# Step-size columns as plain float32 products beside the first tile, and smaller first loads

**Trace summary.** The page is one execution under the profiler, slowest core; times in us unless marked ns, Lnnn a source line. Parts: engine busy times, 40 slices in busy tenths (PEclk is TensorE's granted clock), DMA queues, the critical chain, the costliest instruction groups (busy, mean ns, idle before and its releaser), DMA issues. The chain is left out here.

```text
span 1769.3 us, 29795 instructions
## 1 busy us (share of the span) xinstructions
PE 1721.4 (97%) x11375; PEld 1693.9 (96%) x11375; DVE 1505.8 (85%) x2711; ACT 860.2 (49%) x1278; POOL 552.4 (31%) x420
## 2 busy tenths in 40 slices
PE   7999998999999999999999999899999999999996
PEld 6999998899999999999999999899999999999996
DVE  6747999977677789999999998878888978899887
ACT  5556655444333333357777777433333332333276
POOL 3100220000000012345434444545555644556400
PEclk9999999999999999999999999999999999999998
DMA  4212343253344556799999999999999999999711
GB/s 158 97 60 84 133 142 107 84 185 130 127 139 155 181 183 234 267 318 363 377 357 359 354 354 369 400 391 397 396 396 397 396 398 397 396 396 389 249 61 51
DMA packets 164460, 461.12 MB, mean 261 GB/s; under 512 B 17024, under 2 KB 77376, under 8 KB 161632
## 3 DMA queue, kind: packets, MB, share of 16 engines
q1 hardware_dynamic: 118240, 291.43, 45.6%
q0 software_dynamic: 46080, 167.79, 25.3%
HBM read 404.61 MB, written 54.56 MB: 260 GB/s over the span
## 5 line engine op out<-in xcount | busy, mean ns | idle before, releaser
L171 ACT CAST Rh<-Rw 128x1024 fp32r<-128x1024 f32 x272 | 284.5, 1047 | 344.4 <-DMA Rw<-vn 297.8
L176 DVE TENSOR_TENSOR Rl<-Rw,Rh 128x1024 fp32r<-128x1024 f32 x272 | 332.2, 1222 | 92.8 <-ACT Rh L171 91.8
L1613 POOL DMA_INDIRECT ug<-un,idxU x160 | 240.6, 1504 | 524.3 <-DVE dots L2077 339.4
L1667 PE MATMUL PS<-Hh,Rh 128*128 128x384 f32 x1024 | 344.0, 336 | 10.3 <-DVE Hl L2069 7.2
L1654 PE MATMUL PS<-Xh,Rh 128*128 128x384 f32 x992 | 342.7, 345 | 3.8 <-DVE Rl L176 2.8
L1668 PE MATMUL PS<-Hl,Rh 128*128 128x384 f32 x1024 | 342.8, 335 | 0.0
L1669 PE MATMUL PS<-Hh,Rl 128*128 128x384 f32 x1024 | 342.7, 335 | 0.0
L1655 PE MATMUL PS<-Xl,Rh 128*128 128x384 f32 x992 | 334.2, 337 | 0.0
L1656 PE MATMUL PS<-Xh,Rl 128*128 128x384 f32 x992 | 333.3, 336 | 0.0
L1613 POOL DMA_INDIRECT ug<-vn,idxU x160 | 264.6, 1654 | 215.4 <-DVE yacc L2082 172.4
L1667 PEld LDWEIGHTS PS<-Hh,Rh 128*128 128x128 f32 x1024 | 192.7, 188 | 12.4 <-issue 8.0
(11 more groups left out here) (449 smaller groups left out, 3054.9 us busy)
## 6 DMA issues: line engine op xcount, KB each, us to landing
Rw<-uw SPq DMA_DIRECT2D x144, 512.0 KB, 5.0
Rw<-vn SPq DMA_DIRECT2D x128, 512.0 KB, 13.2
Wr<-wm SPq DMA_DIRECT2D x51, 512.0 KB, 3.3
gates<-stg SPq DMA_DIRECT2D x12, 2048.0 KB, 10.2
acts<-Ab SPq DMA_DIRECT2D x124, 192.0 KB, 5.5
Aq<-acts SPq DMA_DIRECT2D x31, 768.0 KB, 16.6
Gq<-gates SPq DMA_DIRECT2D x30, 768.0 KB, 16.3
L<-acsd SPq DMA_DIRECT2D x4, 1024.0 KB, 7.1
```

Source lines behind the costliest of these rows:

```text
L171: a.copy(self.Rh[:, q, :], self.Rw[:, q, :]).then_inc(self.S("rhi"), 1)
L176: v.tensor_tensor(self.Rl[:, q, :], self.Rw[:, q, :], self.Rh[:, q, :].bitcast(F32), ALU.subtract).then_inc(self.S("rlo"), 1)
L1613: p.indirect_dma_start(out=ug[:, r % 4, :], out_offset=None, in_=un if r < IDC else vn, in_offset=bass.IndirectOffsetOnAxis(ap=idxU[:, r % ...
L1667: pe.matmul(out, Rh[:, q, w], hh, start=(g == 0), stop=False)
```

**Old kernel.**

| | before |
|---|---|
| median of 3 runs | 1769.32 us |
| profiled execution, its span | 1769.3 us |
| TensorE busy | 1721.4 us, 97% |
| VectorE busy | 1505.8 us, 85% |
| ScalarE busy | 860.2 us, 49% |
| TensorE in 0 to 8.63 us | 0.00 us busy |
| TensorE in 23.20 to 60.00 us | 35.03 us busy of 36.80 |

**Reference program.**

```python
xn = rmsnorm(h, norm_mix)                 # h * rsqrt(mean(h^2) + eps) * norm_mix
proj = xn @ w_in
z, xbc, dt, gate, xl = jnp.split(proj, [s1, s2, s3, s4], axis=-1)
dt = jax.nn.softplus(dt + dt_bias)        # 16 heads
xl, lru_buf_new = causal_conv(xl, lru_buf, conv_lru_w, conv_lru_b)
```

**Patch.** The step-size columns are no longer tile 0 of `wm` but an input of their own, `w_dt` (128 x 8 x 16). VectorE multiplies it by norm_mix (`wdg`), and TensorE multiplies it in plain float32 with unsplit h, in four token ranges of 136 that go to four groups of 32 output partitions. These products stand in tile 1, two blocks of h at a time. The split products start with tile 1, whose weights come in two halves, and x comes in four loads of two blocks. The product with ones moves from ahead of tile 2 into it, behind its fifth block. What hung on tile counts (small operations on step sizes) moves one tile later in the loops' numbering.

```diff
-        load(0)
-        for q, r in enumerate((slice(0, 2), slice(2, 4), slice(4, ND))):
+        sp.dma_start(Wr[:, 1, 0:4, :], wm[0, :, 0:4, :]).then_inc(S("lw_in"), 16)
+        sp.dma_start(h[:, 0:2, :], x[:, 0:2, :]).then_inc(S("x_in0"), 16)
+        sp.dma_start(wdr[:, :, :], w_dt).then_inc(S("dtm"), 16)
+        sp.dma_start(Wr[:, 1, 4:ND, :], wm[0, :, 4:ND, :]).then_inc(S("wf1"), 16)
+        for q in range(1, 4):
+            r = slice(2 * q, 2 * q + 2)
             sp.dma_start(h[:, r, :], x[:, r, :]).then_inc(S("x_in%d" % q), 16)
-        load(1)
...
+        def head_steps(k):
+            pe.wait_ge(S("x_in%d" % (k // 2)), 16)
+            pe.wait_ge(S("dt_v"), 1)
+            for c in range(4):
+                r = pe.matmul(PS[32 * c:32 * c + NH, 4, 0:T // 4], wdg[:, k, :], h[:, k, c * (T // 4):(c + 1) * (T // 4)],
+                              start=(k == 0), stop=(k == ND - 1))
+            if k == ND - 1:
+                r.then_inc(S("mm"), 1)
+
+        def first_sum():
+            pe.wait_ge(S("const"), 2)
+            pe.wait_ge(S("sqz"), ND - 1)
+            for q in range(2):
+                m = pe.matmul(pair(3)[:, q, :], ones[:, :], sqz[:, q * HT:(q + 1) * HT], start=True, stop=True)
+            m.then_inc(S("sq_free"), ND)
...
             for k in range(ND):
-                if n == 0:
+                if n == 1:
+                    if k % 2 == 0:
+                        head_steps(k)
+                        head_steps(k + 1)
+                    pe.wait_ge(S("wlo"), 1 + k // 4)
                     pe.wait_ge(S("xlo"), k + 1)
+                if n == 2 and k == 5:
+                    first_sum()
...
# ScalarE
-        hi(0)
+        hi_first(0)
         a.wait_ge(S("par_in"), 16)
         for k in range(ND):
-            a.wait_ge(S("x_in%d" % min(k // 2, 2)), 16)
+            if k == 2:
+                hi_first(1)
+            a.wait_ge(S("x_in%d" % (k // 2)), 16)
             a.activation(xhi[:, k, :], h[:, k, :], ACT.Copy, scale=col("norm_mix", k)).then_inc(S("xhi"), 1)
-        hi(1)
+        hi(2)
...
-            if k == 5:
-                hi(2)
...
# VectorE
-        lo(0)
+        lo_first(0)
         v.wait_ge(S("par_in"), 16)
+        v.wait_ge(S("dtm"), 16)
+        v.tensor_tensor(wdg[:, :, :], wdr[:, :, :], col("norm_mix", 0, ND).unsqueeze(2).broadcast_to([P, ND, NH]),
+                        ALU.mult).then_inc(S("dt_v"), 1)
         for k in range(ND):
+            if k == 2:
+                lo_first(1)
             xlo_(k)
-        lo(1)
+        lo(2)
...
-            if k == 6:
-                lo(2)
         recip(0, rstd[:, :])
...
-                v.tensor_tensor(halves(dts[:, :]), pair(2, NH), halves(rstd[0:NH, :]), ALU.mult).then_inc(S("dt_v"), 1)
-                v.wait_ge(S("dt_v"), 1)
+                for c in range(4):
+                    r = slice(c * (T // 4), (c + 1) * (T // 4))
+                    v.tensor_tensor(dts[:, r], PS[32 * c:32 * c + NH, 4, 0:T // 4], rstd[32 * c:32 * c + NH, r],
+                                    ALU.mult).then_inc(S("dt_v"), 1)
+                v.wait_ge(S("dt_v"), 5)
```

More of the change, by code:

```diff
@@ L177, in lo, with mixer @@
                         ).then_inc(self.S("rlo"), 1)
-def mixer(nc, sh, ring, x, wm, par, head, w_rg, w_ig, conv_in, s0, lru0, ssd_p, ssd_s, conv_o, lru_o):
+def mixer(nc, sh, ring, x, wm, w_dt, par, head, w_rg, w_ig, conv_in, s0, lru0, ssd_p, ssd_s, conv_o, lru_o):
     S, PS, pair, col = sh.sem, sh.PS, sh.pair, sh.col
@@ L223, in mixer @@
     dA = at("dA", A5 + T * 4, [NH, T])
+    wdr = at("wdr", A5 + 2 * T * 4, [P, ND, NH])
+    wdg = at("wdg", A5 + 2 * T * 4 + 512, [P, ND, NH])
     smask = at("smask", A5 + 6 * T * 4, [NH, T])
@@ L279, in load @@
         def load(n):
-            if n >= 2:
+            if n >= 3:
                 sp.wait_ge(S("wlo"), n - 1)
-            sp.dma_start(Wr[:, n % 2, :, :], wm[n, :, :, :]).then_inc(S("wf%d" % (n % 2)), 16)
+            sp.dma_start(Wr[:, n % 2, :, :], wm[n - 1, :, :, :]).then_inc(S("wf%d" % (n % 2)), 16)
         def spread(dst, src, parts, sem):
@@ L301, in sync @@
             load(n)
-            if n == 3:
-                sp.wait_ge(S("dt_v"), 2)
+            if n == 4:
+                sp.wait_ge(S("dt_v"), 6)
                 sp.dma_start(dtd, dts[:, :]).then_inc(S("dtm"), 16)
-                sp.wait_ge(S("dtm"), 16)
+                sp.wait_ge(S("dtm"), 32)
                 sp.dma_start(dtw[:, 6, :], dtd.rearrange("h (q t) -> (h q) t", q=8)).then_inc(S("dtm"), 16)
-            if n == 8:
+            if n == 9:
                 sp.wait_ge(S("spv"), 19)
                 sp.dma_start(spd.rearrange("h (q t) -> (h q) t", q=8), dtw[:, 5, :]).then_inc(S("dtm"), 16)
-                sp.wait_ge(S("dtm"), 48)
+                sp.wait_ge(S("dtm"), 64)
                 sp.dma_start(dts[:, :], spd).then_inc(S("dtm"), 16)
@@ L453, in pair_free @@
             if n == 0:
-                pe.wait_ge(S("dt_v"), 1)
+                pe.wait_ge(S("dt_v"), 5)
             elif i is not None:
@@ L468, in tile @@
             b_hi, b_lo = (xhi, xlo) if n < OL0 else (ylh, yll) if n < OS0 else (yh, yl)
-            pe.wait_ge(S("wlo"), n + 1)
+            if n > 1:
+                pe.wait_ge(S("wlo"), n + 1)
             if n >= 3:
@@ L473, in tile @@
                 pair_free(0)
-            m = NH if n == 0 else P
-            b = 2 if n == 0 else s
             for k in range(ND):
-                if n == 0:
+                if n == 1:
[3 more added lines that the diff above has]
+                    pe.wait_ge(S("wlo"), 1 + k // 4)
                     pe.wait_ge(S("xlo"), k + 1)
+                if n == 2 and k == 5:
+                    first_sum()
                 if n == OL0:
@@ L485, in tile @@
                     for q in range(2):
-                        r = pe.matmul(pair(b, m)[:, q, :], w_sb[:, s, k, 0:m], x_sb[:, k, q * HT:(q + 1) * HT],
+                        r = pe.matmul(pair(s)[:, q, :], w_sb[:, s, k, :], x_sb[:, k, q * HT:(q + 1) * HT],
                                       start=first, stop=last)
@@ L491, in lru_gate @@
             pe.wait_ge(S("act_c"), 2 * (m + 1))
-            pe.wait_ge(S("lw_in"), 64)
+            pe.wait_ge(S("lw_in"), 80)
             if m >= 1:
@@ L643, in sample_state @@
             pe.matmul(PS[:, 4 + b % 2, :], BTb[r, b, :], xwS[r, :], start=True, stop=True).then_inc(S("stm"), 1)
[L645 to L651, removed]
+        for n in range(1, NW):
             tile(n)
@@ L703, in scalar, with hi_first @@
     def scalar(a):
+        def hi_first(q):
+            r = slice(4 * q, 4 * q + 4)
+            a.wait_ge(S("wf1" if q else "lw_in"), 16)
+            a.copy(Whi[:, 1, r, :], Wr[:, 1, r, :]).then_inc(S("whi"), 1)
         def hi(n):
             s = n % 2
-            a.wait_ge(S("wf%d" % s), 16 * (n // 2 + 1))
-            if n >= 2:
+            a.wait_ge(S("wf%d" % s), 16 * ((n + 1) // 2))
+            if n >= 3:
                 a.wait_ge(S("mm"), n - 1)
@@ L819, in scalar @@
                 hi(n + 1)
-            if n == 3:
+            if n == 4:
                 a.preload_act_table(ACT.Exp)
-                a.wait_ge(S("dtm"), 32)
+                a.wait_ge(S("dtm"), 48)
                 a.activation(dtw[:, 0, :], dtw[:, 6, :], ACT.Abs).then_inc(S("spa"), 1)
@@ L828, in scalar @@
                 a.activation(hv[:, 2:3], hv[:, 1:2], ACT.Exp).then_inc(S("spa"), 1)
-            if n == 5:
+            if n == 6:
                 a.wait_ge(S("spv"), 2)
@@ L832, in scalar @@
                 a.activation(lv[:, 2, :], lv[:, 1, :], ACT.Ln).then_inc(S("spa"), 1)
-            if n == 9:
+            if n == 10:
                 a.wait_ge(S("spv"), 26)
@@ L942, in vector, with lo_first @@
         w = S("spv")
+        def lo_first(q):
+            r = slice(4 * q, 4 * q + 4)
+            v.wait_ge(S("whi"), q + 1)
+            v.tensor_tensor(Wlo[:, 1, r, :], Wr[:, 1, r, :], Whi[:, 1, r, :].bitcast(F32), ALU.subtract
+                            ).then_inc(S("wlo"), 1)
         def lo(n):
@@ L1233, in vector @@
                 v.wait_ge(S("mm"), 1)
-                v.tensor_tensor(halves(dts[:, :]), pair(2, NH), halves(rstd[0:NH, :]), ALU.mult).then_inc(S("dt_v"), 1)
-                v.wait_ge(S("dt_v"), 1)
+                for c in range(4):
[3 more added lines that the diff above has]
+                v.wait_ge(S("dt_v"), 5)
                 v.tensor_scalar(dts[:, :], dts[:, :], hv[:, 0:1], None, ALU.add).then_inc(S("dt_v"), 1)
-            if n == 4:
+            if n == 5:
                 bufs = (lambda q: dtw[:, q, :], lambda q: lv[:, q, :])
@@ L1255, in vector @@
                     v.tensor_tensor(b(5), b(5), b(0), ALU.mult).then_inc(w, 1)
-            if n == 6:
+            if n == 7:
                 v.wait_ge(w, 12)
@@ L1272, in vector @@
                 v.tensor_scalar(spl[:, 1, :], lv[:, 5, :], 8.0, None, ALU.mult).then_inc(w, 1)
-            if n == 8:
-                v.wait_ge(S("dtm"), 64)
```

(18 more changed lines are left out.)

**Outcome.** Run time stayed within half a per cent, up by 0.23%.

The changed kernel took 1774.1 us (median of 10 executions, 1769.8 to 1778.46), the kernel before 1769.6 us beside it. The ratio is 1.0023, with a 95% interval of 1.0014 to 1.0032: slower by about 4 us (4.5 us between the medians), outside the range that was given. The profiled execution of the changed kernel took 1777.7 us, the second slowest of the ten, so its trace shows more loss than the median has.

The account below looks back on a forecast made before the run. TensorE is not the limit around the change; tile 3's restart hangs on VectorE's chain, everything behind on TensorE. Tile 3 0.9 us earlier plus 1.7 us of low clock gave +0.8 on 1769.3: 1770.1 us, range 1766.8 to 1773.2.

Parts of the forecast that it names:

- the 0.9 us that the chain on VectorE was to gain: Before tile 3: sum of squares ends about 1.2 us earlier, scalings return 0.3, so tile 3 starts 0.9 us earlier.
- everything behind shifts along: After the beginning: all later work is bound by TensorE and moves by the same sum, +0.8 us.
- The chain on VectorE, not the products, sets the restart of TensorE.: At tile 3: the restart at 32.14 us hangs on VectorE's chain ending in Wlo, not on the products before it.
- Idle time of some 5.7 us, then a low clock for 1.7 us of loss.: Before tile 3: TensorE idles some 5.7 us, then its clock is at the lower level, costing about 1.7 us.
- Four scalings of the step sizes instead of one cost 0.3 us.: In VectorE's chain before tile 3: four scalings in place of one give back about 0.3 us.
- Sum: -0.9 + 1.7 = +0.8 us: Whole kernel: earlier tile 3 plus low clock give +0.8 us on 1769.3, so 1770.1 us.
- The rival that gave 1774 us: Tiles 1 and 2: pauses for x keep the clock low, tile 3 starts 3 us late; 0.15 for slower overall.

**Why the prediction was wrong.**

The kernel got slower mainly because TensorE's clock fell after an idle time that the change itself made: that cost 1.3 to 2.0 us in three traces, the largest loss that the runs pin down. The prediction had this term; what failed was the 0.9 us that the chain on VectorE was to gain (measured: nothing on average) and the step that everything behind shifts along. The prediction gave 1770.1 us, with a range up to 1773.2; the measured median is 1774.1, 4.5 us over the kernel before, while a second measurement of the same kernel gave 1772.8, 2.7 us over it and inside the range. What TensorE no longer had to do at the beginning it spent waiting: 6.04 us of idle time before the third tile of 128 columns, where it had been 1.60. The granted clock then fell to 0.50, and 18 products took 4.06 us instead of 2.25. This is shown: with products that nobody reads in the idle time the clock stayed at 1.00 and the expert stage began 0.1 us late; in a kernel without them, with the third tile starting at the same time to 0.01 us, it began 1.7 us late. (That kernel also counts the copies of a later stage apart, which acts only from 780 us on.) The kernel with the filled idle time took 1770.7 us against 1770.85 for the kernel before. The early delay was 1.7 to 2.7 us in three traces; the rest of the 4.5 us arose behind 750 us, and its cause is open.

Point by point:

- *The chain on VectorE, not the products, sets the restart of TensorE.* Right. With the step-size scaling moved behind the low weights, and no product changed, the third tile started 1.8 us sooner after the product with ones (7.63 us instead of 9.45).
- *Idle time of some 5.7 us, then a low clock for 1.7 us of loss.* The size and the mechanism were right: 6.04 us, and 1.3 to 2.0 us of loss in three traces, worked out as the delay at the expert stage less the delay of the third tile. That the idle time came out so close was luck: TensorE ended the second tile at 27.4 us, not at 25.5, as it had started only 1.1 us earlier instead of 2 and waited 0.92 us for the sum of squares, and the third tile started at 33.4 us, not at 31.2. The two misses cancel.
- *The chain gains 0.9 us, because the sum of squares ends 1.2 us earlier.* This is the first step that failed, together with the next one. In the measured trace the product with ones came 0.58 us later (23.94 us instead of 23.36). Six traces with the new beginning have it at 22.40 to 23.94 us, mean 23.04; two with the old one at 23.36 and 24.06 us, mean 23.71. That is some 0.7 us earlier on average, with a scatter of 1.5 us. ScalarE's one wait of 1.22 us for x was replaced by three of 0.90, 0.77 and 0.54 us for half weights, x and the next weights. The DMA engines also moved less while the small pieces came: 246 to 331 GB/s from 5 to 7 us in the six traces, 361 and 403 in the two with the old beginning.
- *Four scalings of the step sizes instead of one cost 0.3 us.* Less than half of what was measured: from the product with ones to the third tile it took 9.45 us in four traces of the new order against 8.78 in both of the old, so 0.67 us. Four operations of 0.3 us each took the place of one of 0.71. On average the two terms cancel, so the chain gains nothing, where -0.9 us had been forecast; in the two traces of the changed kernel the third tile restarted 1.26 and 0.27 us later than before.
- *Sum: -0.9 + 1.7 = +0.8 us, everything behind shifts along.* With the measured terms the beginning costs 1.7 to 2.7 us in three traces. That alone gives 1771.3 to 1772.3 us, still inside the range.
- *Everything behind shifts along.* The second step that failed, and what put the time outside the range. Up to about 750 us the delay was constant; behind that it was not. In both traces of the changed kernel a load of expert weights landed late near 780 us, TensorE waited 1.0 and 1.2 us, and the delay grew by 1.2 and 1.4 us; with the copies and products of that stage counted apart neither was there. And in all three traces of kernels whose expert stage starts 1.7 us late or more, a gathered row landed late near 1548 us and TensorE waited 2.7 to 2.9 us, after which its clock was low. In the five other traces TensorE's wait there was 0 to 1.1 us.
- *The rival that gave 1774 us* said that waits for the parts of x would keep the clock low through the first two tiles, so that the third starts 3 us late. The time came out near it by luck: in the changed kernel products came at full rate from 13.5 us on, and the second tile ended at 27.4 us, not near 35.

VectorE's and TensorE's timeline and the window of the changed kernel there:

```profile
1548.52 1.28 DVE L2118 SCALAR_TENSOR_TENSOR yacc<-ug,coef,yacc 128x1024 f32<-128x1024 f32 x1 [2.68 <-DMA ug<-vn,idxU]
```

```profile
1552.76 0.66 PE L1704 MATMUL PS<-Hh,Rh 128*128 128x384 f32 x1 [2.90 <-DVE Hl L2105]
```

```profile
1549.00:1555.00 6.00, 3.10 (x12) 2.81 (x12) 6.00 (x6) 2.09 (x2) 2.60 (x2) 0.81 1.02 381
```

And the kernel before at the same place, in timeline and window:

```profile
1542.76 1.29 DVE L2082 SCALAR_TENSOR_TENSOR yacc<-ug,coef,yacc 128x1024 f32<-128x1024 f32 x1 [0.91 <-DMA ug<-vn,idxU]
```

```profile
1546.99 0.41 PE L1667 MATMUL PS<-Hh,Rh 128*128 128x384 f32 x1 [0.95 <-DVE Hl L2069]
```

```profile
1549.00:1555.00 6.00, 6.00 (x36) 6.00 (x35) 5.90 (x6) 0.84 (x2) 4.70 (x3) 1.00 1.05 397
```

The work of that stretch of the kernel before stands some 5.8 us earlier; behind its short wait its products ran at full clock (0.41 us for the first, where the changed kernel's took 0.66).

Three of three against none of five is a pattern, not a proof, and the choice of executions blurs it: the three traced ones took 1776.4 to 1777.7 us, two of them the slowest of their sets and one the second slowest, with medians of 1772.3, 1772.8 and 1774.1 us. Of the medians, 1.4, 2.7 and 4.5 us over the kernel before, the early delays of 1.7, 2.3 and 2.7 us explain the first two nearly whole; only the third, the measurement that fell outside the range, has 1.8 us more. Nothing was run that moves only this gather or only the load near 780 us, so why they land late stays open. The mean granted clock over all executions points the same way: 0.9961 for the kernel before, 0.9931 to 0.9938 for the three sets with the new beginning untouched, 0.9955 with the idle time filled. The kernel with both remedies, the step sizes scaled later and the idle time filled, is a warning against reading more into it: its clock was 0.9947 and its ratio 1.0010, though its beginning was 0.9 us earlier than that of the kernel before. What it loses behind 750 us was not found.

The change's other edit, the copies and the products of a later stage on one semaphore, cost nothing that can be measured in the kernel before: alone there it gave a ratio of 1.0001 (0.9991 to 1.0010). In its own trace it holds back one VectorE operation by 0.17 us. Whether it costs more behind a late beginning, where the load near 780 us comes late, no run separates.

**What to carry to other kernels.**

Work taken off an engine that is about to wait for something else only makes the wait longer. Follow the wait to its end first, here the chain of sum, root, reciprocal and low weights on VectorE, and shorten that: moving the step sizes 1.8 us back in VectorE's order brought the third tile 1.8 us closer, where the removal of 48 products had brought it no closer. A longer wait of TensorE can have a second price, as here the 18 products behind it took 4.06 us instead of 2.25: count it with the gap. And an early delay of 2 us was not handed through unchanged by the late stages here, where the DMA engines were busy without a break (share 1.02 to 1.05 near 1550 us); a range for such a kernel should be wider on the slow side than the sum of the terms.

**What the runs showed of the hardware.**

- The clock does not follow the length of an idle time alone. It was low after 2.90 us near 1550 us in the changed kernel (0.50 in the 2.2 us behind), after 4.21 us before the third tile, and for longer after 6.04 us. With the step sizes moved back it was low even after 1.88 us near 1136 us (0.58 from 1136 to 1139 us). But after 2.73 us near 1455 us, in the kernel with the filled gap, and after 3.10 us near 1137 us, in the kernel with both remedies, no low clock was recorded (1.00 on both sides).
- Short products that go to four groups of 32 output partitions overlap. Sixteen instructions of 136 columns (eight float32 products, recorded as two instructions each) took 0.59 us at the full clock, from 14.62 to 15.21 us, or 37 ns each. In the kernel before, 32 instructions of 128 columns that alternate between two halves of the output took 1.9 us, or 59 ns each. The Trainium skill, "TensorE: Matmul & The Clock Gate", Part 3, gives a speedup of 2.38 times for three such groups with 512 columns; the trace agrees that the groups run side by side (37 ns against 59). The four groups cost TensorE 3.3 us in all, and little of it mattered, as TensorE then waited 0.92 us for the sum of squares and 6.04 us for the third tile's weights.
- The start of the product with ones scattered by 1.5 us between executions of kernels with the same beginning (22.40 to 23.94 us), with the first loads. A change of a microsecond in the first 25 us cannot be read from one trace; the distance between two events behind the loads can, as it was 9.45 or 9.46 us in four traces.
